# 20 of the merge's 32 gate groups of each layer computed beside the recurrence and kept in DRAM, with one ring of PSUM banks

### What is the reference?

```python
def block(x, mod, h0_f, h0_b, on_grid, ...):
    h = rmsnorm(x, norm1_g) * (1.0 + scale1) + shift1
    z = h @ w_in + b_in
    x_r = z[..., :D_RNN]
    y_r = z[..., D_RNN:2 * D_RNN]
    x_f = z[..., 2 * D_RNN:2 * D_RNN + D_FNET]
    g = jax.nn.sigmoid(z[..., 2 * D_RNN + D_FNET:])
    g_a = g[..., :D_MODEL]
    g_b = g[..., D_MODEL:]
    x_r = depthwise_conv(x_r, conv_w, conv_b)
    rec, hf_last, hb_first = rglru_bidir(x_r, ...)
    out_a = (rec * jax.nn.gelu(y_r)) @ w_lru_out
    out_b = fourier_mix(x_f, on_grid) @ w_fnet_out
    mixed = (g_a * out_a + g_b * out_b) @ w_out
    x = x + gate1 * mixed
    h2 = rmsnorm(x, norm2_g) * (1.0 + scale2) + shift2
    uv = h2 @ ffn_w_in
    x = x + gate2 * ((jax.nn.silu(u) * v) @ ffn_w_out)

def rglru_direction(x, wa, ba, wx, bx, lam, h0, reverse):
    r = jax.nn.sigmoid(einsum('blhd,hde->blhe', xh, wa) + ba)
    i = jax.nn.sigmoid(einsum('blhd,hde->blhe', xh, wx) + bx)
    log_a = -LRU_C * r * jax.nn.softplus(-lam)
    a = jnp.exp(log_a)
    b = jnp.sqrt(-jnp.expm1(2.0 * log_a)) * (i * x)
    h[t] = a[t] * h[t-1] + b[t]        # forward and backward, the two are summed
```

### Which lines change?

The gate groups of the output chunks 0 to 4 (20 groups, KEPT) are computed in the steps of the recurrence, with weights loaded for them two groups at a time into buffers of their own (mgw). ScalarE writes each tanh, 128x1024 in float32 (512 KB), to one of two tiles (gst), from where it is stored to DRAM (gd). In the merge the tiles of a chunk are loaded back into space that the recurrence has left (kept, four places for an output chunk's half), and VectorE reads them there. The gates of chunks 5, 6 and 7 are computed in the merge as before, in the order MERGE, in which they stand between the kept chunks; the two groups of chunk 5, half 0, stand ahead of the first group on rg. The reload of x into x0 follows the last kept tiles. In a step, the groups stand in another order on every engine: the gelu groups of chunk i stand ahead of the next step's first gates, gelu on ScalarE is at the end of the same step, VectorE closes chunk i-1 before it takes raw, and several evictions of the Fourier branch change between ScalarE and VectorE. All PSUM groups take their pairs from one ring of four.

```diff
-ADA_MERGE = {0: [6], 1: [7], 2: [8], 3: [9, 10], 4: [11], 5: [12, 13], 6: [14], 7: [15]}
+MG = 5
+MERGE = [0, 5, 1, 2, 6, 3, 4, 7]
+KEPT = [(m_, w_, p_) for m_ in range(MG) for w_ in range(2) for p_ in range(2)]
+FRESH = [m_ for m_ in MERGE if m_ >= MG]
+ADA_MERGE = {5: [6, 7], 1: [8], 2: [9], 6: [10, 11], 3: [12], 4: [13], 7: [14, 15]}
 def ada_in_merge(l, m):
-    return ADA_MERGE[m] if l == 0 else []
+    return ADA_MERGE.get(m, []) if l == 0 else []
...
-FILL_1 = {0: [("xf", 4)], 1: [("xf", 6)], 2: [("s1", 2), ("s1", 3)], 3: [("fold", 0), ("fold", 1)], 4: [("s2", 0, 0), ("s2", 0, 1)]}
-FILL_2 = {0: [("xf", 5)], 1: [("xf", 7)], 2: [("s1", 4), ("s1", 5)], 4: [("s2", 1, 0), ("s2", 1, 1)],
-          6: [("mg", 0, 0, 0), ("mg", 0, 0, 1)], 7: [("mg", 0, 1, 0), ("mg", 0, 1, 1)]}
-FILL_3 = {1: [("s1", 0), ("s1", 1)], 2: [("s1", 6), ("s1", 7)], 3: [("fold", 2), ("fold", 3)],
-          4: [("s2", g_, f_) for g_ in range(2, 4) for f_ in range(2)]}
+FILL_1 = {0: [("mg", 0)], 1: [("mg", 1)], 2: [("mg", 2)], 4: [("s2", 0, 0), ("s2", 0, 1)], 5: [("mg", 6)], 6: [("mg", 10)], 7: [("mg", 15)]}
+FILL_R = {6: [("mg", 11), ("mg", 12)], 7: [("mg", 16), ("mg", 17)]}
+FILL_2 = {0: [("xf", 4), ("xf", 5)], 1: [("xf", 6), ("xf", 7)], 2: [("s1", s_) for s_ in range(2, 6)], 3: [("fold", r_) for r_ in range(4)],
+          4: [("s2", g_, f_) for g_ in range(1, 3) for f_ in range(2)], 5: [("mg", 7)]}
+FILL_3 = {1: [("s1", 0), ("s1", 1)], 2: [("s1", 6), ("s1", 7), ("mg", 3)], 3: [("mg", 4), ("mg", 5)],
+          4: [("s2", 3, 0), ("s2", 3, 1)], 5: [("mg", 8), ("mg", 9)],
+          6: [("mg", 13), ("mg", 14)], 7: [("mg", 18), ("mg", 19)]}
 def on_act(f):
-    return f[0] == "mg" or (f[0] in ("s1", "fold") and f[1] % 2 == 0) or (f[0] == "s2" and f[2] == 0)
+    if f[0] == "s1":
+        return f[1] not in (3, 5)
+    if f[0] == "fold":
+        return f[1] % 2 == 0
+    return f[0] == "mg" or (f[0] == "s2" and f[1] in (0, 3))
+def in_step(i):
+    return FILL_1.get(i, []) + FILL_R.get(i, []) + FILL_2.get(i, []) + FILL_3.get(i, [])
+def gate_buffer(n):
+    return 0 if n < 2 else n % 2
...
+        self.gst = [self.r, self.acc]
+        self.mgw = [at("mgw%d" % i, [128, 8, 128], b_n + (16384, 6144)[i], BF16) for i in range(2)]
...
+        self.kept = [[at("kept%d_%d" % (i, w), [128, PW], b_x0 + 8192 * (0, 2, 1, 3)[i] + 4096 * w) for w in range(2)] for i in range(4)]
...
-    turn = {"all": 0, "gate": 0, "fill": 0}
-    def take(ring, signal, *key):
-        members = {"all": (0, 1, 2, 3), "gate": (0, 1), "fill": (2, 3)}[ring]
-        p = members[turn[ring] % len(members)]
-        turn[ring] += 1
+    turn = [0]
+    def take(signal, *key):
+        p = turn[0] % 4
...
+    def kept_gate(l, n):
+        m, w, p = KEPT[n]
+        b = gate_buffer(n // 2)
+        pe.wait_ge(K.mgl[b], l, n // 2)
+        ps = take(K.act, "mg", l, m, p, w)
+        for qq in range(2):
+            for k in range(8):
+                ins = pe.e.matmul(ps[qq], lhsT=K.mgw[b][:, k, :], rhs=K.hq(k, 2 * p + qq), start=k == 0, stop=k == 7)
+        ins.then_inc(K.mm.sem, K.mm.tick("mg", l, m, p, w))
     def merge_b(l, m, p):
+        pe.wait_ge(K.ld[K.slot_of(l, "merge", m)], l, "merge", m)
         pe.wait_ge(K.act, "fold", l, 2)
         pe.wait_ge(K.vec, "fold", l, 3)
-        pe.wait_ge(K.act, "s2", l, 3, 0)
-        pe.wait_ge(K.vec, "s2", l, 3, 1)
-        ps = take("all", K.vec, "mb", l, m, p)
+        pe.wait_ge(K.vec, "s2", l, 2, 1)
+        pe.wait_ge(K.act, "s2", l, 3, 1)
+        ps = take(K.vec, "mb", l, m, p)
         for qq in range(2):
             q = 2 * p + qq
             for k in range(4):
...
     def step(l, i):
         more = i + 2 < 8
-        if more:
-            raw(l, i + 2, 0, 0, "fill")
-        gate(l, i, 1, 0, 0)
-        if more:
-            raw(l, i + 2, 0, 1, "fill")
-        gate(l, i, 1, 0, 1)
-        if more:
-            raw(l, i + 2, 1, 0, "fill")
-            raw(l, i + 2, 1, 1, "fill")
-        gate(l, i, 0, 1, 0)
-        gate(l, i, 0, 1, 1)
-        if i < 2:
-            xf(l, 4 + 2 * i, 0)
-        else:
-            beside(l, FILL_1.get(i, []))
-        gate(l, i, 1, 1, 0)
-        gate(l, i, 1, 1, 1)
-        if i < 2:
-            xf(l, 4 + 2 * i, 1)
+        beside(l, FILL_1.get(i, []))
+        for d, w in ((1, 0), (0, 1)):
+            for p in range(2):
+                gate(l, i, d, w, p)
+            if more:
+                for qq in range(2):
+                    raw(l, i + 2, w, qq)
+            else:
+                beside(l, FILL_R[i][w:w + 1])
+        for p in range(2):
+            gate(l, i, 1, 1, p)
         beside(l, FILL_2.get(i, []))
         if more:
             for p in range(2):
-                conv(l, i + 2, p, "fill")
-        beside(l, FILL_3.get(i, []))
-        if i > 0:
-            gelu(l, i, 0)
+                conv(l, i + 2, p)
+        if i == 4:
+            beside(l, FILL_3[4])
+        for p in range(2):
+            if (i, p) != (0, 0):
+                gelu(l, i, p)
+        if i != 4:
+            beside(l, FILL_3.get(i, []))
         if i + 1 < 8:
             for p in range(2):
                 gate(l, i + 1, 0, 0, p)
-        gelu(l, i, 1)
...
-        for m in range(8):
-            if m == 0:
+        for m in MERGE:
+            if m == MERGE[0]:
                 for p in range(2):
                     merge_b(l, m, p)
+                for w in range(2):
+                    merge_gate(l, MERGE[1], 0, w)
                 for p in range(2):
                     merge_a(l, m, p)
             else:
                 for p in range(2):
-                    for w in range(2):
-                        merge_gate(l, m, p, w)
+                    if m >= MG and (m, p) != (MERGE[1], 0):
+                        for w in range(2):
+                            merge_gate(l, m, p, w)
                     merge_b(l, m, p)
                     merge_a(l, m, p)
             K.mm.also("ring", l, "merge", m)
...
     def merge_gate(l, m, p, w):
-        n = m * 2 + p
+        n = FRESH.index(m) * 2 + p
         act.wait_ge(K.mm, "mg", l, m, p, w)
         if n >= 2:
-            act.wait_ge(K.vec, "mix", l, (n - 2) // 2, n % 2)
-        if n < 2 and p == 0:
-            act.wait_ge(K.vec, "s2", l, 3, 1)
+            act.wait_ge(K.vec, "mix", l, FRESH[(n - 2) // 2], n % 2)
+        else:
+            act.wait_ge(K.gsw[p], l, len(KEPT) - 2 + p)
         act.e.activation(out=halves((K.ta, K.tb)[w][n % 2][:]), in_=K.pair("mg", l, m, p, w), func=AF.Tanh, bias=K.derv(l, D_HBG + 8 * w + m), scale=0.5).then_inc(K.act.sem, K.act.tick("mg", l, m, p, w))
+    def kept_gate(l, n):
+        m, w, p = KEPT[n]
+        act.wait_ge(K.mm, "mg", l, m, p, w)
+        if n >= 2:
+            act.wait_ge(K.gsw[n % 2], l, n - 2)
+        act.e.activation(out=halves(K.gst[n % 2][:]), in_=K.pair("mg", l, m, p, w), func=AF.Tanh, bias=K.derv(l, D_HBG + 8 * w + m), scale=0.5).then_inc(K.act.sem, K.act.tick("mg", l, m, p, w))
...
     def step(l, i):
-        if i > 0:
-            act.table(SET_GELU)
-            for p in range(2):
-                if (i, p) != (1, 0):
-                    gelu(l, i - 1, p)
         act.table(SET_EXP)
+        for p in range(2):
+            tanh(l, i, 0, 0, p)
+        beside(l, FILL_1.get(i, []))
+        for p in range(2):
+            tanh(l, i, 1, 0, p)
         for d in range(2):
-            for p in range(2):
-                tanh(l, i, d, 0, p)
             exp(l, i, d)
+        beside(l, FILL_R.get(i, [])[:1])
         for p in range(2):
             tanh(l, i, 0, 1, p)
-        beside(l, FILL_1.get(i, []))
+        beside(l, FILL_R.get(i, [])[1:])
         for p in range(2):
             tanh(l, i, 1, 1, p)
         beside(l, FILL_2.get(i, []))
-        if 4 <= i + 2 < 8:
+        act.table(SET_SQRT)
+        root(l, i, 0)
+        if i + 2 < 8:
             for p in range(2):
                 conv(l, i + 2, p)
-        act.table(SET_SQRT)
-        root(l, i, 0)
-        if i < 2:
-            for p in range(2):
-                conv(l, i + 2, p)
-        beside(l, FILL_3.get(i, []))
         root(l, i, 1)
+        if i == 4:
+            beside(l, FILL_3[4])
+        act.table(SET_GELU)
+        for p in range(2):
+            if (i, p) != (0, 0):
+                gelu(l, i, p)
+        if i != 4:
+            beside(l, FILL_3.get(i, []))
...
-        act.table(SET_GELU)
-        for p in range(2):
-            gelu(l, 7, p)
-        for m in range(1, 8):
+        for m in FRESH:
...
     def step(l, i):
         more = i + 2 < 8
+        if i > 0:
+            close(l, i - 1)
         if more:
             raw(l, i + 2, 0)
-        if i > 0:
-            close(l, i - 1)
-        square_step(l, i, 0)
+        for d in range(2):
+            square_step(l, i, d)
         if more:
             raw(l, i + 2, 1)
-        square_step(l, i, 1)
-        input_step(l, i, 0)
-        beside(l, FILL_1.get(i, []))
+        for d in range(2):
+            input_step(l, i, d)
```

(132 more changed lines are left out.)

41 lines of the change are left out of this document (14 added, 27 removed).

### What did one profiled run look like?

One profiled execution on the slowest core, in us unless ns is written; L12 is line 12 of the kernel. 1 busy time (PEld: TensorE's weight loads), 2 busy tenths in 40 slices (PEclk: granted clock), 3 DMA queues, 4 the chain that ended last, 5 costly groups with the idle time before them and its releaser, 6 DMA issues.

```text
span 4363.3 us, 48224 instructions; the slowest of 8 cores (4342.4 to 4363.3 us)
## 1 busy us (share of the span) xinstructions
PE 3962.8 (91%) x19224; PEld 1777.3 (41%) x19224; DVE 2030.7 (47%) x1760; ACT 1585.5 (36%) x1451; POOL 265.1 (6%) x509
## 2 busy tenths in 40 slices
PE   3877999999988799999997789999999778999997
PEld 1333444444433344444443334444444333444443
DVE  2779334222477834322158873522226785352222
ACT  3667114121266613312146641321216573142111
POOL 0000000001000000000100000000100000000000
PEclk9989999999998899999998899999999889999999
DMA  8222455669412213567832231466772223155463
GB/s 170 38 62 37 104 108 90 108 127 159 95 34 53 69 38 82 104 110 128 154 71 43 56 74 25 93 115 117 146 130 50 52 44 75 22 107 83 70 117 85
DMA packets 125898, 376.02 MB, mean 86 GB/s; under 512 B 20976, under 2 KB 41456, under 8 KB 124656
## 3 DMA queue, kind: packets, MB, share of 16 engines
q0 software_dynamic: 72000, 264.27, 37.0%
q1 hardware_dynamic: 53680, 108.68, 7.6%
HBM read 594.94 MB, written 42.21 MB: 146 GB/s over the span
## 4 chain that ended last, share of the span: by engine, by line
PE 75%; ACT 9%; DVE 8%; issue 5%; DMA 2%; SPq 0%; DVEq 0%; ACTq 0%; POOL 0%; POOLq 0%
PE ps_all L523 25%; PE ps_all L549 14%; PE ps_all L478 10%; PE ps_all L500 5%; PE ps_all L383 4%; PE ps_all L412 4%; PE ps_all L469 3%; PE ps_all L396 3%; PE ps_all L490 2%; ACT L77 2%; DVE x L1107 2%; ACT rb L730 1%; ACT rb L810 1%; DVE rb L1040 1%; ACT h L691 1%
## 5 line engine op out<-in xcount | busy, mean ns | idle before, releaser
L523 PE MATMUL ps_all<-h,slot_o 128*128 128x512 bf16 x5376 | 1171.8, 379 | 6.8 <-DMA slot_o<-wi 4.8
L523 PEld LDWEIGHTS ps_all<-h,slot_o 128*128 128x128 bf16 x5376 | 522.4, 98 | 632.3 <-issue 11.1
L549 PE MATMUL ps_all<-uv,slot_d 128*128 128x512 bf16 x2048 | 462.9, 379 | 0.0
L1152 DVE TENSOR_TENSOR uv<-silu,ps_all 128x1024 bf16<-128x1024 f32 x128 | 156.3, 1221 | 638.8 <-PE ps_all L523 564.4
L478 PE MATMUL ps_all<-h,slot_a 128*128 128x512 bf16 x2048 | 452.4, 379 | 0.0
L780 ACT ACTIVATE silu<-ps_all 128x1024 f32<-128x1024 f32 x176 | 180.2, 1024 | 650.2 <-PE ps_all L523 634.4
L412 PE MATMUL ps_all<-conv,lru 128*128 128x512 bf16 x896 | 256.1, 430 | 91.1 <-ACT rb L730 91.1
L704 ACT ACTIVATE sq<-x 128x1024 f32<-128x1024 f32 x112 | 118.4, 1057 | 589.1 <-DVE x L1107 589.1
L730 ACT ACTIVATE rb<-ps_all,der 128x1024 f32<-128x1024 f32 x256 | 273.5, 1108 | 107.5 <-PE ps_all L412 99.9
L549 PEld LDWEIGHTS ps_all<-uv,slot_d 128*128 128x128 bf16 x2048 | 200.3, 98 | 241.7
L478 PEld LDWEIGHTS ps_all<-h,slot_a 128*128 128x128 bf16 x2048 | 199.8, 98 | 240.0
(11 more groups left out here) (124 smaller groups left out, 3932.5 us busy)
## 6 DMA issues: line engine op xcount, KB each, us to landing
slot_o<-wi POOLq DMA_DIRECT2D x176, 512.0 KB, 6.4
slot_a<-wa POOLq DMA_DIRECT2D x62, 768.0 KB, 8.5
slot_d<-wd POOLq DMA_DIRECT2D x64, 704.0 KB, 7.8
slot_a<-wm POOLq DMA_DIRECT2D x32, 768.0 KB, 7.3
xs<-x SPq DMA_DIRECT2D x48, 512.0 KB, 8.0
x<-xs SPq DMA_DIRECT2D x48, 512.0 KB, 10.8
x<-xT SPq DMA_DIRECT2D x32, 512.0 KB, 19.4
slot_o<-wo POOLq DMA_DIRECT2D x32, 512.0 KB, 7.0
```

The lines of the kernel that those rows point to most:

```text
L523: ins = pe.e.matmul(ps[qq], lhsT=K.slot2[s][:, w, k, :], rhs=K.hq(k, 2 * hf + qq), start=k == 0, stop=k == 7)
L549: ins = pe.e.matmul(ps[qq], lhsT=K.slotd[s][:, j, :], rhs=K.uvt(j)[:, qq * QW:(qq + 1) * QW], start=j == 0, stop=j == NJ - 1)
L1152: dve.e.tensor_tensor(out=halves(K.uvt(j)), in0=halves(K.silu[:]), in1=K.pair("uv", l, hf, j), op=ALU.mult).then_inc(K.vec.sem, K.vec.tick ...
```

### What were the times without the change?

| | |
|---|---|
| time, median of 3 | 4363.04 us |
| lowest | 4360.76 us |
| the profiled execution | 4364.61 us, span 4363.3 us on the slowest core |
| spans of the 8 cores | 4342.4 to 4363.3 us |
| mean granted TensorE clock of the cores | 0.964 to 0.968 |
| TensorE (PE) busy | 3962.8 us, 91% |
| VectorE (DVE) busy | 2030.7 us, 47% |
| ScalarE (ACT) busy | 1585.5 us, 36% |

### What was predicted before the run?

TensorE was taken to bound the kernel as a whole (91% busy), but not the recurrence. 4363 - 221 (merge) - 10 (recurrence) + 10 (late tiles) = about 4140 us, 8 times in 10 between 4070 and 4245 us.

### Faster or slower?

Change in run time: -5.0%.

| | before | after |
|---|---|---|
| time, median | 4362.48 us | 4144.4 us |
| lowest | 4360.76 us | 4136.37 us |
| profiled execution | 4364.61 us | 4144.91 us |
| spans of the 8 cores | 4342.4 to 4363.3 us | 4099.1 to 4143.9 us |

The ratio after to before is 0.9495, 95% interval 0.9474 to 0.9517: 5% faster, 218 us by the medians.

The account below looks back on a forecast made before the run.

Parts of the forecast that it names:

- Groups leave the merge: Merge: 16 gate groups of 3.46 us leave it, 55.4 us a layer, 221 us over four layers.
- The recurrence keeps its length or loses 2 to 3 us a layer: Recurrence: takes the moved groups without growing, or gets 2 to 3 us shorter; 10 us over four layers.
- TensorE's 68.8 us of idle time: Three windows covering the second layer's recurrence: idle 23.1, 27.4 and 18.3 us, said to hold the 55.4 us of groups.
- Close ahead of raw: VectorE in the recurrence: 25.3 us of idle time go to waiting for raw, which the new order puts behind close.
- One ring as the danger: Recurrence: evictions behind VectorE's scans hold gates back, 8 us a step, 256 us, about 4400 us; slower by over 2% 0.05.
- Three engines at 80 to 85% mesh imperfectly: Recurrence: three engines this busy do not mesh perfectly, so it keeps its length or loses only 2 to 3 us.
- The trip to DRAM: Merge: reads back 20 tiles of 512 KB a layer; 10 us allowed for late ones in the first layer.

### Why was the prediction right, and where its reasons were not?

**The main cause.** The change is worth 218 us because the steps' new order (on VectorE the closing of a chunk ahead of raw, on TensorE and ScalarE gelu ahead of the next gates, among others) and the one ring of four pairs shortened each recurrence by 39 us, and only then did the 16 gate groups moved out of each merge cost clearly less in the recurrence (34 us) than in the merge (55 us). The four combinations, second layer:

| | recurrence | merge | ratio to the kernel before |
|---|---|---|---|
| kernel before | 295.2 us | 194.5 us | 1 |
| groups moved, old order and two rings | 340.2 us | 143.4 us | 0.9983 |
| new order and one ring, no groups moved | 256.2 us | 192.0 us | 0.9678 |
| both, the change | 289.8 us | 136.6 us | 0.9495 |

Moved into the old order, the groups take 45 us more in the recurrence and give 51 us in the merge, and over the whole kernel nothing is left. In the new order they take 34 us and give 55 us. The order and the ring without them shorten the recurrence by 39 us a layer, and bring 3.2% of the 5.05%, with an interval of 2.2 to 4.2%. On the cores of a die that had no stretch at a granted clock of 0.81 (one that the slowest core after had in its first recurrence) the same shows in the whole span: 4353 us before, 4351 us with the groups alone, 4193 us with order and ring alone, 4108 us with both. So order and ring give 160 us and the groups, put into them, another 86 us.

**Groups leave the merge (forecast 221 us): right.** The forecast was 16 groups of 3.46 us in each of four layers; the four merges of the slowest core together fell from 781.7 to 561.6 us, 220 us.

**The recurrence keeps its length or loses 2 to 3 us a layer: near as a sum, wrong as a mechanism.** The four recurrences of the slowest cores fell by 7.8 us together, where the forecast had 10. That closeness is in part luck: the slowest core after lost some 20 us in its first recurrence at a granted clock of 0.81, and on cores 4 to 7 the four recurrences fell by 22 us. The reason given was that TensorE's 68.8 us of idle time hold the 55 us of groups, with the order as a small help. That step failed. The 68.8 us weren't all the recurrence's: they come from three windows that reach into the merge, and the recurrence itself has 55.2 us (295.2 less 239.98 busy), no more than the groups need. With the groups put into the old order the recurrence grew by 45 us, to 340 us, with TensorE busy for only 289 us of it. Its idle time came from waits in a chain across three engines, and work put into such a chain lengthens it. The sum came out near because two larger terms nearly cancel, minus 39 us a layer for order and ring and plus 34 us for the groups, where the prediction had about minus 3 and 0. That they cancel was luck too.

**Close ahead of raw: the right mechanism, mis-sized.** The prediction saw VectorE wait 25.3 us for raw and named the new order as the remedy, but booked 2 to 3 us a layer for all of the order. With that one swap undone the recurrence was 15 us longer and the kernel took 4181 to 4184 us, 38 us more on the slowest core and 61 us by the mean span of cores without a stretch at 0.81. The wait for raw itself fell to 13.6 us in the new order without the groups; with them it is 29.5 us, as TensorE, which computes raw, is now the busiest engine, and 48.0 us with the swap undone. In the kernel before, VectorE had ended its scans and sat idle until raw came; a timeline of VectorE in the second layer shows it (start us, us, instruction, idle before it):

```profile
1322.44 0.17 DVE L1056 COPY nst<-rb 128x8 f32<-128x8 f32 x1
1328.80 1.28 DVE L981 TENSOR_SCALAR raw<-ps_all,plt 128x1024 bf16<-128x1024 f32 x1 [6.19 <-PE ps_all L383]
1330.00 2.28 DVE L1024 TENSOR_TENSOR rb<-rb,rb 128x2048 f32<-128x2048 f32 x1
```

After, the closing product follows the scans at once (core 6):

```profile
1212.80 0.17 DVE L1101 COPY nst<-rb 128x8 f32<-128x8 f32 x1
1213.08 2.29 DVE L1069 TENSOR_TENSOR rb<-rb,rb 128x2048 f32<-128x2048 f32 x1
1215.54 2.29 DVE L1072 TENSOR_TENSOR rg<-rb,rg 128x2048 bf16<-128x2048 f32 x1 [0.17 <-DVE rb L1069]
1217.75 1.28 DVE L1026 TENSOR_SCALAR raw<-ps_all,plt 128x1024 bf16<-128x1024 f32 x1
```

**One ring as the danger: the opposite is true.** The strongest counter-case was that evictions behind VectorE's scans would hold the gates back in a ring shared by all, 8 us a step. With the two rings put back the kernel took 4219 to 4226 us, 75 to 81 us more, and the recurrence 320 us instead of 290. A ring of two pairs waits for the eviction of the group before the last, one of four leaves each eviction three groups of time. In the kernel with two rings the waits are spread over many groups, so this is the likely reason, and not one that a single row shows. Whether one ring gives anything without the added groups wasn't tried.

**Three engines at 80 to 85% mesh imperfectly: the shares were partly misread, the limit moved.** In the two windows of the recurrence before, TensorE was busy for 82 and 79%, VectorE for 75 and 84% and ScalarE for 66 and 69%. In the new order without the groups VectorE is busy for 239 of 256 us and is the nearest to a limit; with them TensorE is, 271 of 290 us. An estimate from this is that more groups would cost nearly their full time there; no run tried it. With the second gelu group of a step put back behind the next gates the recurrence was 3 to 6 us longer, 17 us over the whole span of cores 4 to 7: a small part of the gain lies there.

**The trip to DRAM (allowed 10 us, in the first layer): too small.** With 12 of the 20 stores and reloads of a layer and the waits for them left out, merges were 5 to 7 us shorter in every layer, 20 to 25 us in all, and the mean span 28 us shorter. The prediction looked for the cost in the first layer alone. What the other 8 cost wasn't tried.

**The clock.** It went from 0.90 to 0.98 in the recurrence of the second layer, as TensorE's share of busy time went from 81% to 94%. The Trainium skill, "TensorE: Matmul & The Clock Gate", section "What's actually happening", says that the throttled state is the default and that activity releases it; the trace agrees in these two rows, and not in the stretches of the last section, where the clock was 0.81 with TensorE busy throughout. What the clock alone gave wasn't measured apart. A bound is in the rows of the same 1031 matmuls: TensorE was busy with them for 240.0 us before and for 221.7 us in the new order without the groups (core 2, clock 0.97), 18 of the 39 us by which that recurrence is shorter. The faster matmuls may be a cause of the shorter recurrence or come with it.

```profile
1157.80:1412.60 254.80, 221.68 (x1031) 97.43 (x1032) 238.09 (x151) 205.10 (x168) 13.19 (x25) 0.97 0.25 50
```

What stays open: the swapped evictions between ScalarE and VectorE and the place of gates against raw on TensorE were not tried one by one. Ring and close ahead of raw, each undone alone in the changed kernel, lengthen the recurrence by 30 and 15 us, the gelu group by 3 to 6; their sum is about the 50 us between the moved groups in the old order and in the new (340 against 290). But the parts were undone one at a time only, and nothing shows that they add up.

### What carries over to other kernels?

Idle time of an engine in a stage of coupled engines isn't room by itself: here TensorE sat idle for 55 us of a recurrence, and 55 us of matmuls put into it made it 45 us longer. Before work is moved into it, follow what ends each wait, and ask whether the added group's eviction stands ahead of what another engine waits for. First take the engines apart (an engine with work that needs nobody, here the closing products, does it before it asks for a result that comes late; banks go round in one ring), then fill. When two terms of a sum rest on one view, test them apart, as a right total can be two wrong terms. And where cores differ, compare stages core by core: the slowest core alone hid 17 us of one experiment here.

### What did the runs show of the hardware?

In the first layer of the changed kernel, cores 0 and 1 had a recurrence of 312 us where the other six had 287 to 293 us. Core 0 from 200 to 280 us and from 320 to 360 us, and ten microseconds out of the middle:

```profile
200.00:240.00 40.00, 36.40 (x153) 15.43 (x151) 36.15 (x23) 30.50 (x26) 2.12 (x4) 0.91 0.40 105
240.00:280.00 40.00, 40.00 (x154) 16.55 (x153) 36.46 (x24) 25.13 (x21) 3.18 (x6) 0.81 0.28 50
...
320.00:360.00 40.00, 40.00 (x169) 17.32 (x168) 29.42 (x17) 27.87 (x25) 1.59 (x3) 0.81 0.13 25
```

```profile
242.00:252.00 10.00, 10.00 (x39) 4.13 (x38) 8.16 (x5) 7.11 (x6) 0.33 (x1) 0.81 0.00 0
```

TensorE was busy throughout the stretches at 0.81, and it had been busy without a pause from 220.4 us until the clock fell at about 230 us. The granted clock of 0.81 is neither of its two levels of 1.2 and 2.4 GHz (0.5 and 1.0), and ten microseconds alone show the same 0.81; whether it is a mean of the two over shorter times isn't shown. The matmuls were slower to match, 4.38 us for a group of 16 where the same core took 3.62 us shortly before:

```profile
207.87 3.62 PE L412 MATMUL ps_all<-h,xrw 128*128 128x512 bf16 x16
240.46 4.38 PE L412 MATMUL ps_all<-h,xrw 128*128 128x512 bf16 x16
```

On core 6 the clock was 0.97 over its whole first recurrence. Cores 2 and 3 had the same in the fourth layer, with recurrences of 308 and 310 us where the others had 286 to 288 us: on core 2 the clock was 0.82 from 3310 to 3450 us, with TensorE busy for 139.1 of the 140 us. So all four cores of one die lost some 20 us in one recurrence each, and none of the other die did; one of the four is the core that sets the time. On the other die the change is worth 245 us by the mean span (4353.1 to 4107.7 us). The same 0.81 stands in the profile of the new order without moved groups on cores 4 to 7, for longer in that of the two rings on cores 0 to 3, and in none of the other five. What lowered the clock isn't shown.
